# Eight products per bank in turns, or grouped by kind over four banks: the weight chunks of a two-layer transformer kernel

### What does this kernel compute?

```python
def reference(x, ...):
    h = x
    for i in range(DEPTH):                 # 2
        a = _rmsnorm(h, norm_mix[i])
        y = _mla(a, ...) if i == 0 else _swa_sinks(a, ...)
        h = h + y
        h = h + _conv_ffn(_rmsnorm(h, norm_ffn[i]), ...)
    return _rmsnorm(h, final_norm)

def _conv_ffn(h, w_in, conv_w, conv_b, w_out):
    u = h @ w_in                           # 2048 x 11264
    ...                                    # causal convolution over 3 tokens, then split in two
    return (jax.nn.silu(gate) * val) @ w_out   # 5632 x 2048
```

### What does the change do?

In `w_chunk` the loop over the two contraction tiles becomes the outer one. For the first of them (k = 0) the high products of all tiles go one by one into their banks, then the low ones; for the second the low ones come first, then the high ones. The products, their operands and the waits stay the same. The other users of `feature_tile` (start of the input projection) and `token_chunk`, `narrow_chunk` and `rows_half` are not touched.

```diff
                 s = n.mod(SLOTS)
                 pe.wait_ge(lo_ready, (n + 1).v)
-                for j, m in enumerate(tiles):
-                    for k in range(2):
-                        c = k * COLS + m * P
-                        z = feature_tile(b0 + j, w_hi[s][:, c:c + P], w_lo[s][:, c:c + P],
-                                         op[:, kt0 + k, :, :], first and k == 0, last and k == 1)
+
+                def high(j, c, x, start, stop):
+                    return mm(ps[:, b0 + j, 0:2 * T], w_hi[s][:, c:c + P], x, start=start, stop=stop)
+
+                def low(j, c, x):
+                    return mm(ps[:, b0 + j, 0:T], w_lo[s][:, c:c + P], x[:, 0, :], start=False, stop=False)
+                for k in range(2):
+                    x = op[:, kt0 + k, :, :]
+                    for j, m in enumerate(tiles):
+                        if k == 0:
+                            z = high(j, k * COLS + m * P, x, first, False)
+                        else:
+                            z = low(j, k * COLS + m * P, x)
+                    for j, m in enumerate(tiles):
+                        if k == 0:
+                            z = low(j, k * COLS + m * P, x)
+                        else:
+                            z = high(j, k * COLS + m * P, x, False, last)
                 return z
```

### Where does the old version spend its time?

The page is one execution under the profiler, slowest core; times in us unless marked ns, Lnnn a source line. Parts: engine busy times, 40 slices in busy tenths (PEclk is TensorE's granted clock), DMA queues, the critical chain, the costliest instruction groups (busy, mean ns, idle before and its releaser), DMA issues.

```text
span 1992.6 us, 33224 instructions
## 1 busy us (share of the span) xinstructions
PE 1979.7 (99%) x11726; PEld 1746.3 (88%) x11726; DVE 1418.9 (71%) x1969; ACT 992.0 (50%) x1180; POOL 143.9 (7%) x157
## 2 busy tenths in 40 slices
PE   9999999999999999999999999999999999999998
PEld 8998888888888888888899899888888888888886
DVE  6856788877887786554567668788778877865444
ACT  6556445555545554343455654554555555534433
POOL 1112220000000000110120004100000000011000
PEclk9999999999999999999999999999999999999999
DMA  8566655555555555556575445655555556676654
GB/s 299 177 196 161 196 188 189 177 200 191 189 175 193 193 194 192 190 176 205 191 237 179 132 136 179 197 184 178 190 193 195 189 183 196 207 235 213 200 188 137
DMA packets 106870, 379.67 MB, mean 191 GB/s; under 512 B 12107, under 2 KB 12684, under 8 KB 106668
## 3 DMA queue, kind: packets, MB, share of 16 engines
q1 hardware_dynamic: 102332, 362.22, 54.7%
q0 software_dynamic: 4176, 16.07, 3.2%
q10 hardware_dynamic: 288, 0.33, 0.1%
HBM read 368.09 MB, written 10.49 MB: 190 GB/s over the span
## 4 chain that ended last, share of the span: by engine, by line
PE 96%; DVE 2%; DMA 1%; SPq 0%; ACT 0%; issue 0%; ACTq 0%
PE ps L429 46%; PE ps L432 24%; PE ps L823 4%; PE ps L822 4%; PE ps L821 4%; PE ps L723 2%; PE ps L725 2%; PE ps L724 2%; DMA raw<-weights 1%; DVE w_lo L1172 1%; PE ps L761 1%; PE ps L784 1%; PE ps L459 1%; PE ps L460 1%; PE ps L458 1%; PE ps L772 1%
## 5 line engine op out<-in xcount | busy, mean ns | idle before, releaser
L1172 DVE TENSOR_TENSOR w_lo<-raw,w_hi 128x1024 fp32r<-128x1024 f32 (+1 forms) x678 | 824.9, 1230 | 498.5 <-ACT w_hi L861 477.2
L861 ACT ACTIVATE w_hi<-raw 128x1024 fp32r<-128x1024 f32 (+1 forms) x678 | 710.4, 1054 | 778.4 <-PE ps L432 454.9
L429 PE MATMUL ps<-op_in,w_hi 128*128 128x512 f32 x2992 | 1026.4, 391 | 1.7 <-DVE w_lo L1205 0.9
L432 PE MATMUL ps<-op_in,w_lo 128*128 128x256 f32 x2992 | 812.3, 282 | 0.0
L429 PEld LDWEIGHTS ps<-op_in,w_hi 128*128 128x128 f32 x2992 | 548.9, 188 | 106.1 <-issue 1.3
L432 PEld LDWEIGHTS ps<-op_in,w_lo 128*128 128x128 f32 x2992 | 564.8, 189 | 15.7
L429 PE MATMUL ps<-op_ffn,w_hi 128*128 128x512 f32 x704 | 243.1, 390 | 0.0
L432 PE MATMUL ps<-op_ffn,w_lo 128*128 128x256 f32 x704 | 195.8, 282 | 0.0
L429 PEld LDWEIGHTS ps<-op_ffn,w_hi 128*128 128x128 f32 x704 | 131.1, 188 | 26.5
L821 PE MATMUL ps<-w_hi,op_ffn 128*128 128x512 f32 x352 | 139.5, 396 | 0.0
L822 PE MATMUL ps<-w_lo,op_ffn 128*128 128x512 f32 x352 | 139.5, 396 | 0.0
(11 more groups left out here) (218 smaller groups left out, 2052.4 us busy)
## 6 DMA issues: line engine op xcount, KB each, us to landing
raw<-weights SPq DMA_DIRECT2D x662, 512.0 KB, 4.1
raw<-weights SPq DMA_DIRECT2D x16, 384.0 KB, 3.1
bias_rows<-brow POOLq DMA_DIRECT2D x1, 6144.0 KB, 36.1
win_bias<-bias_rows POOLq DMA_DIRECT2D x4, 1024.0 KB, 8.4
h<-xt SPq DMA_DIRECT2D x8, 256.0 KB, 7.2
raw<-weights SPq DMA_DIRECT2D x8, 256.0 KB, 6.2
x_tok<-x_rows SPq DMA_DIRECT2D x4, 512.0 KB, 8.7
h_rows<-h_blocks POOLq DMA_DIRECT2D x16, 128.0 KB, 5.5
```

The source lines that it names most:

```text
L429: return mm(ps[:, bank, 0:2 * T], whi, op, start=start, stop=stop)
L432: return mm(ps[:, bank, 0:T], wlo, op[:, 0, :], start=False, stop=False)
L861: f(w_hi[s][:, 0:cols], raw[s][:, 0:cols], ACT.Copy).then_inc(hi_ready, 1)
L1172: v.tensor_tensor(w_lo[s][:, 0:cols], raw[s][:, 0:cols], w_hi[s][:, 0:cols].bitcast(F32), ALU.subtract).then_inc(lo_ready, 1)
```

### What were the times without the change?

| | |
|---|---|
| median of 3 runs | 1994.18 us (1993.44 to 1996.38) |
| span of the profiled execution | 1992.6 us; no time besides the span was kept for it |
| granted TensorE clock, mean | 0.999 |
| TensorE products, busy | 1979.7 us (99%), 11726 |
| TensorE weight loads, busy | 1746.3 us (88%), 11726 |
| VectorE / ScalarE / GpSimd, busy | 1418.9 (71%) / 992.0 (50%) / 143.9 (7%) us |
| chain of waits, L429 (high) and L432 (low) | 46% and 24% of the span |

### What did the forecast say?

TensorE, busy for 99% of the span, was taken as the bound; 444 four-tile chunks at 25 to 29 ns more each give 11 to 13 us, so 1994.2 + 13 = 2007 us, range 1996 to 2013.

### What happened to the run time?

Slower: a run takes 0.71% more time than it did.

The changed kernel takes 2008.40 us (median of three, 2008.37 to 2009.14) against 1994.18 us, a ratio of 1.0071 with a 95% interval of 1.0057 to 1.0085. The profiled spans are 2006.5 us and 1992.6 us. The granted clock is 0.999 in both.

The account below looks back on a forecast made before the run.

Parts of the forecast that it names:

- TensorE bounds the kernel, and nothing else moves: Where the change acts, TensorE is busy for 99% of the span; no product, load or wait is removed, only moved.
- Uniform streams run at 234.2 and 116.7 ns a product, 4.2 ns more a pair than turns: Elsewhere in the kernel before, products of one width: a high and a low step cost 350.9 ns, a pair in turns 346.7.
- The group's last chunk, in twos, already shows 3.6 ns, half of the price: In a group's last chunk, three sets of two lows and two highs take 697 ns a set, against 693 for two pairs.
- before as after: In a group's last chunk, two lows and two highs follow each other both before and after the change.
- 25 to 29 ns a chunk, 11 to 13 us, and under 1 us from the last chunks: Sum over 444 four-tile chunks not last in their group, 11 to 13 us; the 56 last ones add under 1 us.
- Seven exchanged steps per chunk: In each four-tile chunk not last in its group, seven pairs in turns become seven high-to-high and seven low-to-low steps.
- Runs over four banks may shed the cost of a return to the same bank: Rival for runs of highs or lows: 4 ns saved on 3,100 pairs would give 1982 us; chance of faster 0.08.

### Why was the prediction right?

**The main cause.** TensorE, which bounds the kernel, took longer over the same products once they came in long runs of one width. In turns of 512 and 256 columns a pair took 346.7 ns from start to start; with most of the chunks regrouped into runs of four 350 ns, in the changed kernel 351 ns (22.455 us for 64 pairs). The 500 four-tile chunks have eight pairs each, and 0.248 us more per eight chunks makes 15.5 us, against 14.2 us measured (the interval reaches from 11.4 to 17.0 us). With turns of the two widths in the middle chunks (the 389 that are neither first nor last of a group), but every product sent to another bank than the one ahead of it, the kernel took 1994.04 us; with the grouped order there and all products in one bank it took 2006.18 us. So the order of widths is the cause, and the spread over four banks has no part in it.

The price is that of the wide products. Averaged over the middle chunks of the traces, a 512-column product took 228.3 ns in turns and 233.3 ns in runs of four, a 256-column product 118.3 and 116.7 ns: some 5 ns lost on the one, under 2 ns won on the other.

**"TensorE bounds the kernel, and nothing else moves."** Right. Its busy share stayed at 99%, VectorE's split of the chunks took 826.9 us against 824.9 us, and no wait of TensorE exceeds 1.6 us in the profile after.

**"Uniform streams run at 234.2 and 116.7 ns a product, 4.2 ns more a pair than turns."** Right, and the step that carried the forecast. The prediction read these from other parts of the kernel before, where only 512-column or only 256-column products follow each other. The grouped products ran at 234 and 117.5 ns in the changed kernel. That other operands and banks were used there did not matter.

**"The group's last chunk, in twos, already shows 3.6 ns, half of the price."** In that chunk the kernel before issues high, low, low, high for each tile. This step failed, though it hardly moved the sum. Runs of two in the middle chunks took 347.0 ns a pair and 1995.22 us in all, a ratio of 1.0004 (0.9994 to 1.0014), no difference that can be measured. So there is no price per step between equals. The 3.6 ns were read from starts rounded to 10 ns, over three sets; over 54 such chunks three sets take 2087 ns on average, about 2 ns more per set than turns. Nor does this order stand "before as after": the change gives the last chunks four, eight, four like the others.

Yet length of run is not all either. With the middle chunks in runs of four, these last chunks, in the same twos as before, took 2120 ns for three sets. What counts is also what ran ahead.

**"25 to 29 ns a chunk, 11 to 13 us, and under 1 us from the last chunks."** The term was a little too small. Seven exchanged steps per chunk was the wrong count: once runs are long, all eight pairs run at the slower pace, and the last chunks, which had hardly paid before, pay in full too (2779 ns a chunk before, 2811 ns after). Measured, it is 0.248 / 8 = 31 ns a chunk where TensorE runs without a pause, and a total of 14.2 us where 13 was forecast, a difference inside the interval. The count came near because the changed kernel has only long runs; a price per step would have given 2001 us for runs of two, which took 1995.22 us.

**"Runs over four banks may shed the cost of a return to the same bank."** This rival, a faster kernel at 1982 us, fell: with turns kept, leaving the bank at every step gave 1994.04 us, a ratio of 0.9998 (0.9989 to 1.0008). There is no such cost to shed.

The Trainium skill (TensorE: Matmul & The Clock Gate, Back-to-back issue gap) gives the gap of an isolated product as its columns at 2.4 GHz plus 2.5 ns, and says that for 512 columns this is more than a stream needs. By the formula, as an estimate, that is 216 and 109 ns, with no term for the order. The streams of this trace do not agree: 234 and 117 ns in runs, and a dependence on order. The measurement decides.

**What stays open.** Why the wide products slow down, and why twos keep the pace of turns by themselves but not behind runs of four. The mean granted clock was 0.999 in every run, so it is no lower clock that the records show; bank, weight buffer and rereading of the operand are ruled out by the runs with every product in another bank, with all in one, and with alternating weight buffers. Whether grouping the wide products alone, with the narrow ones at most two by two, brings the price was not tried. Runs of narrow products are not needed for it: where only wide ones follow each other in the kernel before, they took 234.2 ns.

### What carries over to other kernels?

Where TensorE is the bound and products of two widths feed the same sums, issue them in turns; two by two throughout cost the same here, but twos behind longer runs did not, and grouping them by kind cost 0.7%. Grouping for the sake of the banks or the operand bought nothing here: neither had a price. A new order can also change the pace of products beside it that keep theirs. To price a new order, look for a stretch of the same profile that already runs in such an order, and measure start to start over many products rather than trusting busy time or a few rounded starts.

### What did the runs show of the hardware?

The pace depends on the history of widths, and in these runs as a step, not a slope: 1994.04 us with turns and 1995.22 us with runs of two, then 2006.57, 2006.21 and 2006.18 us with runs of three, four and eight in the same 389 chunks. In long runs both widths cost the same per column (233.3 / 512 and 116.7 / 256 both give 0.456 ns), while in turns the wide product takes 228.3 / 512 = 0.446 ns and the narrow one 118.3 / 256 = 0.462 ns.

The history reaches beyond the run itself. A chunk of threes and twos paid as much as one of fours, its twos 349.8 ns a pair where twos throughout took 346.9 ns. And last chunks of one and the same order took 2087 ns for three sets of twos behind turns, and 2120 ns behind runs of four.
